# Expert tokens moved through DRAM rows by indirect DMA, and the order of the down projections at an expert's end

**Profiler page.** How to read it: one execution, slowest core, us unless ns; L and a number is a source line. 1 busy time by engine, 2 the same in 40 slices (tenths; PEclk the granted TensorE clock), 3 DMA queues, 4 the chain that set the end, 5 groups by cost and what they waited for, 6 DMA issues and landing times.

```text
span 1884.9 us, 21405 instructions
## 1 busy us (share of the span) xinstructions
PE 1768.1 (94%) x8010; PEld 1423.5 (76%) x8010; DVE 1239.5 (66%) x1065; ACT 1007.9 (53%) x970; POOL 28.1 (1%) x49
## 2 busy tenths in 40 slices
PE   6999979999979999599999999999999999999996
PEld 6955668888779556578878788788788788788784
DVE  4534454444454344478788788698687787787785
ACT  4324343434342243167667577577576676676573
POOL 0000010000010000100000000000000000000000
PEclk9865889999988558699999999999999999999998
DMA  9601055555542011279889889799699698898892
GB/s 296 223 27 45 34 179 180 198 179 193 178 133 93 0 45 34 78 278 371 318 313 380 300 306 368 261 365 372 248 371 358 251 379 309 306 373 318 292 377 91
DMA packets 204372, 443.90 MB, mean 236 GB/s; under 512 B 10848, under 2 KB 33952, under 8 KB 204320
## 3 DMA queue, kind: packets, MB, share of 16 engines
q1 hardware_dynamic: 203040, 442.36, 65.6%
q10 hardware_dynamic: 1280, 0.85, 0.2%
HBM read 442.14 MB, written 1.05 MB: 235 GB/s over the span
## 4 chain that ended last, share of the span: by engine, by line
PE 90%; DVE 4%; issue 2%; ACT 2%; POOL 1%; DMA 0%; POOLq 0%; DVEq 0%; SPq 0%; ACTq 0%
PE ps L598 23%; PE ps L599 23%; PE ps L600 23%; PE ps L790 4%; PE ps L969 3%; PE ps L814 2%; PE ps L802 2%; PE ps L911 2%; PE ps L1010 1%; PE ps L690 1%; PE ps L816 1%; ACT w_hi L1068 1%; ACT zone L1060 1%; PE ps L829 1%; PE ps L951 1%
## 5 line engine op out<-in xcount | busy, mean ns | idle before, releaser
L1348 DVE TENSOR_TENSOR w_lo<-raw,w_hi 128x2048 fp32r<-128x2048 f32 x410 | 937.1, 2289 | 299.0 <-ACT w_hi L1068 298.6
L1068 ACT ACTIVATE w_hi<-raw 128x2048 fp32r<-128x2048 f32 x410 | 785.2, 1915 | 398.7 <-PE ps L600 396.8
L598 PE MATMUL ps<-w_hi,hg_hi 128*128 128x512 f32 x896 | 355.5, 397 | 1.4 <-DVE hg_lo L1776 1.4
L600 PE MATMUL ps<-w_hi,hg_lo 128*128 128x512 f32 x896 | 350.5, 391 | 0.0
L599 PE MATMUL ps<-w_lo,hg_hi 128*128 128x512 f32 x896 | 350.3, 391 | 0.0
L598 PE MATMUL ps<-w_hi,act_hi 128*128 128x512 f32 x576 | 225.5, 392 | 4.3 <-DVE act_lo L1656 2.4
L600 PE MATMUL ps<-w_hi,act_lo 128*128 128x512 f32 x576 | 225.0, 391 | 0.0
L599 PE MATMUL ps<-w_lo,act_hi 128*128 128x512 f32 x576 | 224.9, 390 | 0.0
L600 PEld LDWEIGHTS ps<-w_hi,hg_lo 128*128 128x128 f32 x896 | 169.1, 189 | 36.0
L598 PEld LDWEIGHTS ps<-w_hi,hg_hi 128*128 128x128 f32 x896 | 169.5, 189 | 35.3 <-DVE hg_lo L1776 1.6
L599 PEld LDWEIGHTS ps<-w_lo,hg_hi 128*128 128x128 f32 x896 | 169.6, 189 | 33.9
(11 more groups left out here) (225 smaller groups left out, 1687.5 us busy)
## 6 DMA issues: line engine op xcount, KB each, us to landing
raw<-in_moe_w_gate_dram SPq DMA_DIRECT2D x112, 1024.0 KB, 5.4
raw<-in_moe_w_up_dram SPq DMA_DIRECT2D x112, 1024.0 KB, 5.5
raw<-in_moe_w_down_dram SPq DMA_DIRECT2D x112, 1024.0 KB, 5.2
raw<-in_w_in_dram SPq DMA_DIRECT2D x16, 1024.0 KB, 6.7
raw<-in_ffn_w_gate_dram SPq DMA_DIRECT2D x16, 1024.0 KB, 5.1
raw<-in_ffn_w_up_dram SPq DMA_DIRECT2D x16, 1024.0 KB, 5.0
raw<-in_ffn_w_down_dram SPq DMA_DIRECT2D x16, 1024.0 KB, 5.0
raw<-in_w_o_dram SPq DMA_DIRECT2D x8, 1024.0 KB, 7.1
```

Source lines behind the costliest of these rows:

```text
L598: pe.matmul(out, lhs[0], rhs[0], start=start, stop=False, skip_group_check=True)
L600: return pe.matmul(out, lhs[1], rhs[0], start=False, stop=stop, skip_group_check=True)
L1068: act.activation(w_hi[:, n % SPLITS, 0:words], raw[:, n % RING, 0:words], ACT.Copy).then_inc(hi_ready.sem, 1)
L1348: dve.tensor_tensor(w_lo[:, n % SPLITS, 0:words], raw[:, n % RING, 0:words], w_hi[:, n % SPLITS, 0:words].bitcast(F32), ALU.subtract).then ...
```

**Timings so far.**

- time, three runs: 1875.2, 1878.27, 1897.01 us (median 1878.27)
- span of the profiled execution: 1884.9 us
- PE, DVE, ACT busy: 94%, 66%, 53% of the span
- chain that ended last: PE 90%, DVE 4%, issue 2%, ACT 2%
- mixture stage, from the first gather to the last scatter matmul: 789.6 to 1871.2 us
- HBM read, written: 442.14 MB, 1.05 MB

**Reference program.**

```python
def _rmsnorm(x, g):
    y = x * lax.rsqrt(jnp.mean(x * x, axis=-1, keepdims=True) + NORM_EPS)
    return y * g

def _swiglu(h, wg, wu, wd):
    a = jnp.einsum('bsd,df->bsf', h, wg)
    b = jnp.einsum('bsd,df->bsf', h, wu)
    return jnp.einsum('bsf,fd->bsd', jax.nn.silu(a) * b, wd)

def _moe(h, w_router, w_gate, w_up, w_down):
    logits = jnp.einsum('bsd,de->bse', h, w_router)
    top_v, top_i = lax.top_k(logits, TOP_K)          # TOP_K = 2
    top_w = jax.nn.softmax(top_v, axis=-1)
    combine = jnp.sum(jax.nn.one_hot(top_i, N_EXPERTS) * top_w[..., None], axis=-2)
    y = jnp.zeros_like(h)
    for e in range(N_EXPERTS):                        # 8
        y = y + combine[..., e:e + 1] * _swiglu(h, w_gate[e], w_up[e], w_down[e])
    return y

def reference(x, ...):
    for l in range(DEPTH):                            # 2
        x = x + _rmsnorm(_hybrid_mixer(_rmsnorm(x, g_pre_mix[l]), ...), g_post_mix[l])
        h = _rmsnorm(x, g_pre_ffn[l])
        f = _swiglu(h, ...) if l % 2 == 0 else _moe(h, ...)
        x = x + _rmsnorm(f, g_post_ffn[l])
    return x
```

**Change tried.** Two buffers of 2048 rows of 4 KB in DRAM are added: `slots_in` and `slots_out`, 128 rows for each expert of each pass. During the first layer's mixer GpSimd's queue copies `x` into them, 12 transfers of 1 MB from DRAM to DRAM. The router computes for each token the two row numbers of its slots (`pick_row`). Four indirect DMAs write the normalised rows `hn` into `slots_in`; an expert's 128 rows are loaded with one transfer of 512 KB (`xg`) and turned by eight transposes (`turn_gathered`). The expert's output is stored to `slots_out` with one transfer of 512 KB by ScalarE's queue. After the last expert four indirect DMAs read every token's two rows back into `raw`, and VectorE combines them with the two weights. The one-hot matrices, their building, the scatter matmuls and the additions to `f_acc` are gone. The next expert's first up projection now stands ahead of this one's last down projection, on all engines and in the order of the weight loads.

```diff
+        slots_in = nc.dram_tensor("slots_in", (2 * N_EXP * P, D), F32, kind="Internal").ap()
+        slots_out = nc.dram_tensor("slots_out", (2 * N_EXP * P, D), F32, kind="Internal").ap()
...
+            mg, mu, md = (w[name][0] for name in ("moe_w_gate", "moe_w_up", "moe_w_down"))
+            rows_in = slots_in.rearrange("(e p) n -> e p n", p=P)
+            def xg_load(e):
+                sp.dma_start(xg, rows_in[e]).then_inc(xg_landed.sem, 16)
+            def first_pieces(r):
+                up_pieces(MOE_AT, r, mg[0], 0)
+                up_pieces(MOE_AT + 2, r, mu[0], 0)
+            def expert_pieces(e, ei, first=False, last_one=False):
+                r = e * ECH
+                for ch in range(1, ECH):
                     at = MOE_AT + 6 * ch - 2
-                    if ch == 0:
-                        up_pieces(MOE_AT, r, mg, 0)
-                        up_pieces(MOE_AT + 2, r, mu, 0)
-                    elif ch < ECH:
-                        up_pieces(at, r, mg, ch)
-                        if gains and ch == 1:
-                            gpre_load(3)
-                            gpost_load(3)
-                        up_pieces(at + 2, r, mu, ch)
-                        down_pieces(at + 4, r, md, ch - 1)
-                    else:
-                        down_pieces(at, r, md, ch - 1)
-            expert_pieces(0, 0, gains=True)
-            with sp.Fori(1, N_EXP) as e:
-                expert_pieces(e * ECH, e)
+                    up_pieces(at, r, mg[ei], ch)
+                    if first and ch == 1:
+                        gpre_load(3)
+                        gpost_load(3)
+                        sp.wait_ge(rows_placed.sem, 16 * 2 * NT)
+                        xg_load(0)
+                    up_pieces(at + 2, r, mu[ei], ch)
+                    if ch == 2 and not last_one:
+                        sp.wait_ge(xg_turned.sem, e * 2 + 2)
+                    down_pieces(at + 4, r, md[ei], ch - 1)
+                    if ch == 2 and not last_one:
+                        xg_load(e + 1)
+                at = MOE_AT + 6 * ECH - 2
+                if last_one:
+                    down_pieces(at, r, md[ei], ECH - 1)
+                else:
+                    up_pieces(at, r, mg[ei + 1], 0)
+                    up_pieces(at + 2, r, mu[ei + 1], 0)
+                    down_pieces(at + 4, r, md[ei], ECH - 1)
+            first_pieces(0)
+            expert_pieces(0, 0, first=True)
+            with sp.Fori(1, N_EXP - 1) as e:
+                expert_pieces(e, e)
+            expert_pieces(N_EXP - 1, N_EXP - 1, last_one=True)
...
+                        if layer == 0:
+                            for i in range(2 * N_EXP * P // S):
+                                pool.dma_start(slots_in[i * S:(i + 1) * S, :], x_in[0]).then_inc(slots_filled.sem, 16)
+                            for i in range(N_EXP * P // S, 2 * N_EXP * P // S):
+                                pool.dma_start(slots_out[i * S:(i + 1) * S, :], x_in[0]).then_inc(slots_filled.sem, 16)
                         to_rstd(0, 4, o_sq, o_sq.at(layer, 4), o_rstd)
                         to_rstd(4, 2, o_sq, o_sq.at(layer, 6), o_rstd)
+                    if b == 3:
+                        pool.wait_ge(slots_filled.sem, 16 * (3 * N_EXP * P // S))
+                        pool.wait_ge(rows_ready.sem, 1)
+                        for pick in range(2):
+                            for t in range(NT):
+                                at = pick * NT + t
+                                pool.indirect_dma_start(
+                                    out=slots_in, out_offset=bass.IndirectOffsetOnAxis(ap=pick_row[:, at:at + 1], axis=0),
+                                    in_=hn[:, t, :], in_offset=None).then_inc(rows_placed.sem, 16)
+                        pool.wait_ge(y_stored.sem, 16 * N_EXP)
+                        pool.wait_ge(y_whole.sem, 1)
+                        for t in range(NT):
+                            for pick in range(2):
+                                at = pick * NT + t
+                                pool.indirect_dma_start(
+                                    out=raw[:, 2 * t + pick, 0:D], out_offset=None, in_=slots_out,
+                                    in_offset=bass.IndirectOffsetOnAxis(ap=pick_row[:, at:at + 1], axis=0)
+                                    ).then_inc(y_back.sem, 16)
...
-            def gather(n_sel):
-                pe.wait_ge(sel_ready.sem, n_sel)
+            def turn_gathered(e):
+                pe.wait_ge(xg_landed.sem, e * 16 + 16)
                 for half in range(2):
                     for k in range(4):
-                        for t in range(NT):
-                            last = pe.matmul(ps[:, 6 + half, k * P:(k + 1) * P],
-                                             view(zone, HN + t * D + 4 * half + k, [[KD, P]]), sel[:, t, :],
-                                             start=(t == 0), stop=(t == NT - 1))
-                    last.then_inc(gathered.sem, 1)
-            def expert_up(e, ch):
-                if ch == 0:
-                    pe.wait_ge(hg_ready.sem, e * 2 + 2)
-                gate_up(MOE_AT + (6 * ch - 2 if ch else 0), e * ECH, e * ECH + (DCH + ch + 1),
-                        lambda k, t: (hg_hi[:, k, :], hg_lo[:, k, :]), 1)
-            def expert_down(e, ch):
-                down(MOE_AT + (6 * ch + 8 if ch < ECH - 1 else 6 * ECH - 2), e * ECH, e * ECH + (DCH + ch + 1),
-                     1, ch == 0, ch == ECH - 1)
+                        last = pe.transpose(ps[:, 6 + half, k * P:(k + 1) * P], view(zone, XG + 4 * half + k, [[KD, P]]),
+                                            ident)
+                    last.then_inc(xg_turned.sem, 1)
+            def expert_up(r, step, ch):
+                gate_up(MOE_AT + (6 * ch - 2 if ch else 0), r, step, lambda k, t: (hg_hi[:, k, :], hg_lo[:, k, :]), 1)
             def expert(e, last_one):
+                r, step = e * ECH, e * ECH + (DCH + 1)
                 for ch in range(1, ECH):
-                    expert_up(e, ch)
-                    expert_down(e, ch - 1)
-                    turn(e * ECH + (DCH + ch + 1), 1)
-                    if ch == 1:
-                        pe.wait_ge(selw_ready.sem, e * 2 + 2)
-                        for t in range(NT):
-                            last = pe.transpose(ps[:, 6, t * P:(t + 1) * P], sel_w[:, t, :], ident)
-                        last.then_inc(selw_turned.sem, 1)
-                pe.wait_ge(selwt_ready.sem, e + 1)
-                if not last_one:
-                    gather(e * 2 + 4)
-                expert_down(e, ECH - 1)
-                if not last_one:
-                    expert_up(e + 1, 0)
-                pe.wait_ge(y_ready.sem, e + 1)
-                for i in range(4):
-                    t, n = divmod(i, 2)
-                    if i >= 2:
-                        pe.wait_ge(added.sem, e * 4 + (i - 1))
-                    pe.matmul(ps[:, 6 + n, :], sel_wt[:, t, :], y_sb[:, n, :], start=True, stop=True
-                              ).then_inc(scattered.sem, 1)
-                if not last_one:
-                    turn(e * ECH + (DCH + ECH + 1), 1)
+                    expert_up(r, step + ch, ch)
+                    if ch == ECH - 1 and not last_one:
+                        turn_gathered(e + 1)
+                    down(MOE_AT + 6 * ch + 2, r, step + (ch - 1), 1, ch == 1, False)
+                    turn(step + ch, 1)
+                if last_one:
+                    down(MOE_AT + 6 * ECH - 2, r, step + (ECH - 1), 1, False, True)
+                else:
+                    pe.wait_ge(hg_ready.sem, e * 2 + 4)
+                    expert_up(r, step + ECH, ECH)
+                    down(MOE_AT + 6 * ECH + 2, r, step + (ECH - 1), 1, False, True)
+                    turn(step + ECH, 1)
             def moe_pass(base):
-                gather(base * 2 + 2)
-                expert_up(base, 0)
+                turn_gathered(base)
+                pe.wait_ge(hg_ready.sem, base * 2 + 2)
+                expert_up(base * ECH, base * ECH + (DCH + 1), 0)
                 turn(base * ECH + DCH + 1, 1)
...
+            def copy_y(e, n, r):
+                wait_piece(act, piece_used, n, r)
+                act.activation(y_sb, ps[:, 4:6, :], ACT.Copy).then_inc(y_ready.sem, 1)
+            def store_y(e):
+                act.wait_ge(y_ready.sem, e + 1)
+                act.dma_start(rows_out[e], y_sb.rearrange("p n c -> p (n c)")).then_inc(y_stored.sem, 16)
...
+                if last_one:
+                    chunk(at, r, step + (ECH - 1), 1, tail=8)
+                    copy_y(e, at + 7, r)
+                    store_y(e)
+                    return
+                split(at + 4, r)
+                silu(at + 1, r, step + (ECH - 1), 1)
+                split(at + 5, r)
+                split(at + 6, r)
+                split_gathered(e + 1)
+                split(at + 7, r)
+                split_act(step + (ECH - 1), 1)
+                split(at + 8, r)
```

(212 more changed lines are left out.)

**Estimate beforehand.** The prediction took TensorE to bound the mixture, with the weight stream just behind. From 1878 us it took 98 us for eight experts and added 22 us for start, end and prefill copies: 1802 us, range 1782 to 1840 us.

**After the run.** Run time went down by 3.4%.

| | before | changed |
|---|---|---|
| median time | 1876.74 us (4 runs) | 1817.61 us (4 runs) |
| lowest, highest | 1869.9, 1897.01 us | 1809.23, 1830.59 us |
| span of the profiled execution | 1884.9 us | 1814.0 us (time 1815.86 us) |
| HBM read, written | 442.14, 1.05 MB | 461.01, 19.92 MB |

The ratio is 0.9661, with a 95% interval from 0.9615 to 0.9708: the kernel is 3.4% faster (the two medians alone give 3.2%). The predicted time was 1802 us, the range 1782 to 1840 us.

What follows compares the result with a forecast made beforehand.

Steps and rivals of the forecast that it cites:

- TensorE bounds, the stream is close behind: In the mixture, an expert wants 118 us of TensorE and 120.5 us of transfers at 374 GB/s; 121.5 us taken.
- The strongest way to a slower kernel: In the mixture, added writes and reads slow the weight stream to about 340 GB/s: 133 us an expert, 1898 us in all.
- the 17 us at an expert's end: Per expert beyond 116.7 us of useful work: gather 7.8, scatter 5.1, its waits 3.0 us, small stalls; about 1 us stays.
- 98 us forecast: Saving over the mixture's eight experts, at 121.5 us each or 972 us in all, against 1069.7 us before.
- The start: Before the first expert: row numbers, indirect writes, first token load and transposes replace a 7.9 us gather, 10 us more.
- The end: After the last expert: store, four indirect reads and two combining steps replace 3.9 us of scatter, 10 us more.
- the prefill: In the first mixer: 12 copies lie off the path and add 2 us.
- 98 - 22: Whole kernel: 98 us saved over eight experts, less 22 us added by start, end and prefill copies.

**Why the prediction was right, and which step of it missed.**

The forecast was 1802 us with a range from 1782 to 1840 us; measured were 1817.61 us, against 1876.74 us before.

**The main cause.** The kernel is faster because TensorE, which sets the pace of the mixture, lost work and waits at every expert's end. The eight experts took 1067.2 us before and 963.5 us after, 103.7 us less. One run kept the DRAM rows and put back the old order of the last down projection; its experts took 987.6 us. So 79.6 us came from the one-hot work that is gone, and 24.1 us from the order. Of the 79.6 us the gather is the largest part: its matmuls put back as dead work in the changed kernel cost 52.4 us, 7.5 us each.

What is left of the 79.6 us, some 27 us, is the scatter, net of the transposes that came in. Its four matmuls put back as dead work cost 17.4 us. The rest was not isolated by a run, but the traces nearly account for it. In the kernel before the scatter kept TensorE busy for 36.9 us inside this stage (40.8 us less the last one's 3.9 us), some 10.6 us of it because its second half ran at 1.2 GHz behind the wait for VectorE, and its matrices' transposes took 3.1 us. Two things have to be taken off: 7.3 us of transposes that came in with the DRAM rows, and 5.4 us by which TensorE is busier with the old order than with the new one, at a clock that also fell behind some of its waits. That leaves 27.3 us, an estimate from these rows.

**Idle time went with the order, not with the scatter.** TensorE was idle for 29.2 us of the stage before, 23.1 us of it inside the scatter. With the scatter gone and the old order kept it was idle for 27.9 us: in place of VectorE's additions it now waited for the product of the next expert's first chunk, 2.2 us at each end, and for its split. With the new order it was idle for 9.3 us.

**TensorE bounds, the stream is close behind.** This was right. The forecast allowed 121.5 us an expert, from 118 us of TensorE work and 120.5 us of transfers at 374 GB/s; measured were 963.5 / 8 = 120.4 us. The stream did not set that pace: TensorE waited only 3.1 us for fresh weights in the whole stage, and where the gather's work was put back it was paid at 7.5 us each while the stream fell to 316 GB/s in a stretch with one of them. The strongest way to a slower kernel was that token writes and reads slow the stream to 340 GB/s. It didn't happen: the stage moved 365 GB/s on average and up to 394 GB/s in 50 us. The Trainium skill, "DMA: Bandwidth & Descriptors", Where 436 GB/s comes from, puts the HBM side of such loads at about 358 GB/s a core. By that rate an expert's 45.1 MB would take 126 us (an estimate from the page), and the measured 120.4 us an expert are below it; the same page (Measured) says that each core gets about that much when both cores of a pair stream, and here one core runs alone.

**What the 17 us at an expert's end were.** The forecast put them down to gather, scatter and the scatter's waits, and took all of it to go with the one-hot work. It gave the order no price of its own. The sum was near (98 us forecast, 103.7 us measured), the attribution was not: without the new order the change gave 79.6 us, and the waits of some 3 us an expert stayed, with another cause. That the sum came out is in part luck.

**The start.** 10 us were allowed, 3.9 us measured from the router to the first up matmul (31.1 us before, 35.0 us after). The four indirect writes land 4.1 us after the last issue and the tokens load in 3.3 us, and what they replace, the building of the one-hot matrices and a gather of 7.9 us, was nearly as long.

**The end.** 10 us were allowed, 9.6 us measured. The store takes 2.8 us, the four indirect reads 9.3 us from the first issue to the last landing, the combining steps 4.1 us.

**The step that missed: the prefill.** The 12 copies of 1 MB in the first mixer were put down as off the path, at 2 us, and no row stood behind that. The copies do not wait for the attention: they start at 37.9 us, ahead of it, when the last input-projection weights are in flight. These weights took 45.9 us to land instead of 12.3 us, TensorE waited 24.0 us, and the router started 20.8 us later. With only the start of the copies moved behind the first attention scores, the weights landed in 12.2 us and the kernel took 1788.87 us, ratio 0.9494: 28.7 us less than the changed kernel by the medians, about 31 us by the two ratios. The wait that went away is 24.0 us of it. About 6 us more lie in the first layers of that trace, where the granted clock was higher for a part of the attention (0.67 against 0.50 from 140 to 160 us); their cause is not shown. The Trainium skill, "DMA: Bandwidth & Descriptors", Issuing engines are not separate DMA queues, says that transfers started by different engines run on the same 16 DMA engines and interleave. This trace agrees: the copies came from GpSimd's queue, the weights from SyncE's, and the weights paid 33.6 us.

**How the errors add up.** The forecast was 76 us less (98 - 22), and the two traces differ by 70.9 us. The stretch with the prefill cost 18.8 us more than allowed; against it the experts gave 5.7 us more, the start cost 6.1 us less, and the end and the last norm 1.9 us less. So the errors mostly cancelled, which is luck. The medians differ by 59.1 us. The 11.8 us between this and the traces belong to no step of the forecast: they lie within the spread of single executions (1869.9 to 1897.01 us before), and their cause stays open.

**What to carry to other kernels.**

Work that TensorE does only to move data was worth nearly its full duration here, where TensorE sets the pace (7.5 us of the gather's 7.8 us). A matmul chain that ends in vector work wants another projection behind it: taking out the matmuls in such a gap removed their own time, and the gap stayed until the order changed (29.2, 27.9 and then 9.3 us idle). A transfer with slack should be issued where the queues are idle and not merely as early as it can be: one wait ahead of the 12 copies removed 24.0 us of idle TensorE time. Ask of every added transfer what else is in flight at the moment that it starts, not what the queues do on average in its stage.

**What the runs showed that was not expected.**

- In the kernel before, the wait of 3.30 us between two pairs of full float32 matmuls was followed by a granted clock of 0.50 at six of seven ends. At one of them the two matmuls behind it took 3.78 us, where the two ahead of it took 1.88 us. At the first end the clock stayed up behind the same wait, and they took 1.99 us:

```profile
945.61 1.99 PE L1010 MATMUL ps<-zone 128*128 128x512 f32 x4 [3.30 <-DVE zone L1765]
```

- In the run with the old order and no scatter TensorE stood for 2.2 us at the same place. At four of the seven ends the granted clock stayed at 1.00 behind it, as in the first two rows below (the wait is 3.00 - 1.08 and 2.00 - 1.70 us there). At the other three it fell to 0.50, as in the last row, behind a wait of the same length. What decides between them is not shown.

```profile
1087.00:1090.00 3.00, 1.08 (x5) 0.56 (x3) 2.65 (x2) 2.20 (x2) 0.00 (x0) 1.00 1.01 374
1090.00:1092.00 2.00, 1.70 (x9) 1.38 (x10) 2.00 (x2) 0.63 (x2) 0.00 (x0) 1.00 1.04 377
...
1213.00:1215.00 2.00, 2.00 (x8) 1.71 (x7) 2.00 (x2) 0.60 (x1) 0.00 (x0) 0.50 0.99 369
```

- Profiled executions with the same program up to the router reached it at 786.9, 788.6, 791.0 and 798.5 us. So a difference of some us in the first layers of a single execution is no finding, and the stage was compared from its own start to its own end.
- An indirect DMA of 128 rows of 4 KB took GpSimd 0.93 to 1.13 us to issue, and the last of four landed 4.1 us (writes) and 5.6 us (reads) after its issue; the reads took 6.4 us in the run with the scatter's matmuls put back.
